# Attention rounds: value products and the next scores as one block on TensorE, after all transposes

### Which function is being tuned?

```
# first block: neighbourhood attention, 8 heads of 64; dilated attention, 3 groups of 4 heads
scores = einsum(q, k) * dh ** -0.5 + bias        # masked
p = softmax(scores)
o = einsum(p, v)
# second block: grouped attention, 16 query heads, 4 key heads, 768 keys
def gqa_attend(q, k, v):
    s = jnp.einsum('bkgqd,bksd->bkgqs', q, k) * (HEAD_DIM_2 ** -0.5)
    p = jax.nn.softmax(s, axis=-1)
    return jnp.einsum('bkgqs,bksd->bkgqd', p, v)
```

### What was edited?

In a round in which there are value products to read and the new pair's `needs` are already met (`joined`), all transposes are made first, with a `yield` behind each group of four as before. Then follow the value products of pair i-3 and the scores of pair i with no `yield` between, then `finish` of pair i-3. Before, the value products stood behind the first group of transposes, and the scores came last, each with a `yield` behind it. A round that isn't joined is as before. In the list of each engine the steps move accordingly: `normed` comes behind the transposes' copies, and `finish` behind the maxima and exponentials of the new scores.

```diff
@@ -836,18 +836,28 @@
             if turn:
                 shares(pairs[i - 2])
             turns = s2(pairs[i - 2]) if turn else iter(())
+            waits = [key for key in (pairs[i][0].get("needs", ()) if i < n and pairs[i][0] is not None else ()) if key not in emitted]
+            joined = read and not waits and i < n and pairs[i][0] is not None
             for _ in turns:
                 yield
-                break
-            if read:
+                if not joined:
+                    break
+            if read and not joined:
                 done = normed(128 * len(pairs[i - 3][0]["sizes"]), *s3(pairs[i - 3]))
                 yield
             yield from turns
+            if joined:
+                done = normed(128 * len(pairs[i - 3][0]["sizes"]), *s3(pairs[i - 3]))
+                s1(pairs[i])
+                if "scored" in pairs[i][1]:
+                    emitted.add(pairs[i][1]["scored"])
             if read:
                 finish(pairs[i - 3][0], *done)
                 if "done" in pairs[i - 3][1]:
                     emitted.add(pairs[i - 3][1]["done"])
-            if i < n and pairs[i][0] is not None:
+            if joined:
+                yield
+            elif i < n and pairs[i][0] is not None:
                 for key in pairs[i][0].get("needs", ()):
                     yield from after(key)
                 s1(pairs[i])
```

### What did one profiled run look like?

One profiled execution on the slowest core, in us unless ns is written; L12 is line 12 of the kernel. 1 busy time (PEld: TensorE's weight loads), 2 busy tenths in 40 slices (PEclk: granted clock), 3 DMA queues, 4 the chain that ended last, 5 costly groups with the idle time before them and its releaser, 6 DMA issues. The chain is left out here.

```text
span 2731.2 us, 38769 instructions
## 1 busy us (share of the span) xinstructions
PE 2599.1 (95%) x15062; PEld 2188.5 (80%) x15062; DVE 1539.2 (56%) x2378; ACT 1091.1 (40%) x1988; POOL 997.5 (37%) x547
## 2 busy tenths in 40 slices
PE   7998999999999899998999999999899998899998
PEld 5776788888888767777888888888788887788887
DVE  5544233787766356567656555555767767622224
ACT  5453433523323455555211212235555555522223
POOL 4345534556544322223333323341222122444444
PEclk9999999999999999999999999999999999999999
DMA  8634123354452100010433433311111211132222
GB/s 311 235 128 153 58 86 103 131 178 161 154 168 88 32 24 24 24 40 29 154 108 108 139 109 121 119 62 55 39 47 55 70 45 35 62 98 96 97 96 77
DMA packets 81461, 267.79 MB, mean 98 GB/s; under 512 B 8704, under 2 KB 16512, under 8 KB 81280
## 3 DMA queue, kind: packets, MB, share of 16 engines
q1 hardware_dynamic: 78944, 259.68, 28.6%
q10 hardware_dynamic: 2048, 4.33, 0.5%
q0 software_dynamic: 288, 1.31, 0.1%
HBM read 260.57 MB, written 4.72 MB: 97 GB/s over the span
## 5 line engine op out<-in xcount | busy, mean ns | idle before, releaser
L2276 POOL TENSOR_TENSOR SLO<-RAW,SHI 128x1024 fp32r<-128x1024 f32 (+1 forms) x290 | 717.0, 2475 | 1056.2 <-ACT SHI L2105 1056.2
L2105 ACT ACTIVATE SHI<-RAW 128x1024 fp32r<-128x1024 f32 (+1 forms) x334 | 345.0, 1037 | 937.5 <-PE PS L2542 934.9
L2540 PE MATMUL PS<-HLh,SHI 128*128 128x512 f32 (+1 forms) x1800 | 703.2, 391 | 7.8 <-DVE HLl L2345 4.7
L2541 PE MATMUL PS<-HLl,SHI 128*128 128x512 f32 (+1 forms) x1800 | 680.7, 378 | 0.0
L2542 PE MATMUL PS<-HLh,SLO 128*128 128x512 f32 (+1 forms) x1800 | 680.4, 378 | 0.0
L2540 PEld LDWEIGHTS PS<-HLh,SHI 128*128 128x128 f32 x1800 | 342.6, 190 | 78.3 <-issue 17.5
L2542 PEld LDWEIGHTS PS<-HLh,SLO 128*128 128x128 f32 x1800 | 342.2, 190 | 63.5
L2541 PEld LDWEIGHTS PS<-HLl,SHI 128*128 128x128 f32 x1800 | 343.3, 191 | 61.1 <-issue 5.6
L2540 PE MATMUL PS<-hh,SHI 128*128 128x512 f32 (+1 forms) x1024 | 365.5, 357 | 3.1 <-POOL hl L2295 2.1
L2542 PE MATMUL PS<-hh,SLO 128*128 128x512 f32 (+1 forms) x1024 | 356.5, 348 | 0.0
L2541 PE MATMUL PS<-hl,SHI 128*128 128x512 f32 (+1 forms) x1024 | 354.9, 347 | 0.0
(11 more groups left out here) (264 smaller groups left out, 3878.0 us busy)
## 6 DMA issues: line engine op xcount, KB each, us to landing
RAW<-in_k_w SPq DMA_DIRECT2D x318, 512.0 KB, 3.5
ADA<-in_k_w SPq DMA_DIRECT2D x132, 512.0 KB, 4.3
early<-in_k_w SPq DMA_DIRECT2D x12, 512.0 KB, 15.2
RAW<-in_k_w SPq DMA_DIRECT2D x16, 256.0 KB, 2.7
XL<-in_xT SPq DMA_DIRECT2D x4, 512.0 KB, 8.2
bi<-in_k_bias SPq DMA_DIRECT2D x16, 128.0 KB, 3.9
out<-XL SPq DMA_DIRECT2D x16, 128.0 KB, 1.8
bi<-in_k_bias SPq DMA_DIRECT2D x8, 192.0 KB, 2.8
```

The source lines that it names most:

```text
L2105: eng.activation(u.hi, u.w, ACT.Copy).then_inc(S["a_hi"], 1)
L2276: eng.tensor_tensor(u.lo, u.w, u.hi.bitcast(F32), ALU.subtract).then_inc(S["g_lo"], 1)
L2540: eng.matmul(st.out, lh, rh, start=st.first and j == 0, stop=False)
L2541: eng.matmul(st.out, lh, rl, start=False, stop=False)
```

### What were the times without the change?

| | |
|---|---|
| median of 3 runs | 2734.46 us (2733.83 to 2734.96) |
| profiled execution, its own time | 2733.0 us |
| its span in the trace | 2731.2 us |
| TensorE matmul busy | 2599.1 us, 95% of the span |
| VectorE busy | 1539.2 us, 56% |
| ScalarE busy | 1091.1 us, 40% |
| GpSimd busy | 997.5 us, 37% |
| granted TensorE clock, mean | 0.986 |

### What was expected?

The prediction took TensorE to set the time: 33 joined rounds times 0.2 us saved 6.6 us, less one for new waits, giving 2729.0 us, a gain of 0.20%, with a range of 2719 to 2740 us.

### What happened to the run time?

The edit cost 1.1% of the run time.

The changed kernel takes 2766.04 us (median of 4 runs, 2764.01 to 2767.44) against 2734.71 us before on the same chip: a ratio of 1.0113, with a 95% interval of 1.0101 to 1.0125. It is slower by about 31 us.

A forecast was written before the change was run, and what follows sets the result against it.

The forecast's parts named there:

- counting only TensorE's own order: Where attention rounds are woven with dense products: nothing computed less, one dense-product cut fewer per joined round, 6.6 us saved.
- 1 us for new waits: Allowance taken off the 6.6 us saving for waits that the new order might bring.
- small waits before: TensorE's waits in the second woven stretch: no releaser there sums to over 4.4 us.
- its stretch: Second stretch of attention rounds woven with dense products; TensorE said to set the time, busy 262.01 of 280 us.
- The sum of 6.6 us saved: Over both attentions' joined rounds: 33 times 0.2 us, all on TensorE as the bounding engine.
- The number of joined rounds: Of 32 rounds in the second attention and 16 in the first, 30 to 35 were counted as joined.
- The number of cuts: Dense products cutting in between value products and scores: one such place fewer per joined round, 33 taken.
- The price of 0.2 us a cut: About 0.1 us slower first dense product after a score or value block, plus 0.09 us empty pipe before scores.
- The way to the other side that was named: Transposes' copies queue behind exponentials and output split; TensorE waits 0.6 us in 33 rounds, 20 us, giving 2748 us.
- The chance of 0.22 for slower: Whole kernel: 0.22 for slower by over 0.2%, beside 0.44 for faster by over 0.2% and 0.34 for within 0.2%.

### Why was the prediction wrong?

**The main cause.** The whole loss is made in the eight joined rounds in which a query tile ends, that is, in which the last value products are made ahead of its output products (in the second attention a query tile is the projection of two heads' queries, used in four rounds). Seven of them are in the second attention, where the lost time lies. With these left unjoined and the other 22 joined, the kernel took 2733.09 us against 2736.19 us before (ratio 0.9991, 0.9982 to 1.0000); with these alone joined it took 2775.63 us (ratio 1.0150). In such a round the last value products of a tile are followed at once by the next scores. What TensorE has to do next, but for the sums of the next query projection's norm, needs ScalarE, VectorE or GpSimd: the rotation product (for the rotary embedding) needs that head norm, the output products need the split of the attention output into its halves, and then their banks need the residual addition. ScalarE and VectorE run their parts of the program in order, and the new scores' maxima and exponentials stand first. In the changed kernel the scores begin at 1071.50 us, their exponentials are made until 1077.6 us, and the rotation product starts at 1079.91 us after 4.92 us of waiting. Five of the seven rounds have such a wait, 24.6 us in sum; a sixth of this kind, of 4.7 us, isn't in a joined round and stands in the kernel before too. In one more of the seven TensorE waits 4.0 us for the output split. In the kernel before, transposes stood between these value products and the next scores; the head norm that the rotation product needs was made in that time, and the output split ahead of the new scores' exponentials. Why the kernel with the eight rounds alone is 10 us slower than the one with all 30 (2766.04 us) stays open.

**Several things hang on the same exponentials, so that one repair shows the next wait.** With dense products put ahead of the rotation product the head norm's five new waits went, the output products waited 31.6 us for the output split, and the kernel took 2782.92 us. With the output split alone moved ahead of the scores it took 2757.19 us. With both it took 2753.14 us, still 16 us over the kernel before beside it, and the next wait was for the bank that VectorE frees behind the maxima (five new waits of 1.7 us). With no round joined, but five query tiles' head norms and rotation products held back until right behind a pair's scores, the kernel took 2757.62 us, 23 us more than before, with nearly the same waits for the head norm (28.4 us in sum against 29.4 us in the changed kernel).

**The clock.** Of the 34.9 us by which the second attention grew, 23.5 us are time in which TensorE isn't busy, and 11.4 us are the same matmuls taking longer. In the 3 us behind a wait of 4.92 us the granted clock was 0.51, that is 1.2 of 2.4 GHz; two products of 512 columns started 0.42 us apart there and 0.24 us apart at full clock. The Trainium skill, page "TensorE: Matmul & The Clock Gate", section "HAM oscillation — how this bites in real kernels", describes a kernel whose waits between groups of matmuls throttle the next group to half clock. The trace agrees with that, 0.51 behind the wait, though the wait here is for ScalarE and VectorE and not for a transfer. That the waits cause the fall was not shown by an experiment of its own: filling them with extra products failed, because the bank that they write came free late. It is borne out by the kernel in which only the 22 other rounds are joined: the waits went, and the stage's clock was 0.99 again, against 0.94 in the changed kernel.

**The step that failed: counting only TensorE's own order.** The prediction added up what changes in TensorE's list and took off 1 us for new waits. In the second attention TensorE was idle for 23.5 us more, and 11.4 us of slower matmuls came with it. The prediction read small waits before (none over 4.4 us in sum in its stretch) as room. Its stretch began at 960 us and so left out the one wait of this kind that the kernel before has, 4.73 us of the rotation product for a head norm, until 933.22 us. The waits were small because the order gave each chain across engines enough TensorE work to hide behind: the norms' sums stood among transposes and ahead of the scores, and the rotation product behind the scores. What had to be asked of each moved step was which chain its old place was covering.

**The sum of 6.6 us saved.** It was 33 joined rounds with one cut less each, at 0.2 us a cut. The number of joined rounds was right (30 to 35 forecast, 30 counted: 23 in the second attention and 7 in the first block's). The number of cuts, places where dense products stand between other blocks, wasn't. In TensorE's instruction list the unbroken groups of dense products fell from 307 to 291, by 16 and not by 33, since the dense products that are kept out between value products and scores go in elsewhere. The price of 0.2 us a cut could not be confirmed. With the 22 harmless rounds joined there are 291 groups too, 16 fewer at 0.2 us would be 3.2 us, and the time fell by 3.1 us; but the interval reaches from 4.9 us to nothing, and the second attention in the trace was no shorter (338.4 against 337.3 us).

**The way to the other side that was named.** It put 0.6 us on each of 33 rounds, 2748 us, by copies of transposes queued behind exponentials. The queue was the right one, and the moved output split was part of it. But the waits for the transposes' copies were 4.5 and 2.9 us in sum. The loss came in few large pieces, five new waits of 4.9 us and one of 4.0 us, the five on a chain that the prediction left out, as it did the effect on the clock. The chance of 0.22 for slower was too low for a change that moves steps in three engines' queues.

### What carries over to other kernels?

Where a program order is shared by all engines, a step on TensorE is also a place in ScalarE's and VectorE's queues. Before two blocks are put together, list what TensorE does right behind them, and for each item what it needs from the other engines and what now stands ahead of that in their queues. If several items need the same engine, moving one shows the next. Treat the rounds in which the next work depends on the round itself apart: here 22 rounds could be joined at no cost and 8 could not.

### What was not expected of the hardware?

Short waits of TensorE, which sets the time here, came with a cost beyond their length. In the second attention 23.5 us more of idle time came with 11.4 us of slower matmuls, and the granted clock stood at 0.51 for about 3 us behind the wait of 4.92 us in the changed kernel. The clock fell behind shorter waits too: in the kernel with dense products ahead of the rotation product and the output split ahead of the scores, the granted clock was 0.50 from 1072.5 to 1075.5 us, behind a wait of 1.73 us. Behind a wait of 3.48 us in the kernel before it stayed at 1.00 (972.4 to 976.4 us). So the length of one wait does not tell whether the clock falls.

At full clock two products of 512 columns start 0.24 us apart (1209.60 and 1209.84 us in the kernel before), at the low level 0.42 us. The Trainium skill, page "TensorE: Matmul & The Clock Gate", section "Wait — 56ns, not 53.3ns?", gives start-to-start times at 512 columns of 426.7 ns at the low level and 215.7 ns at the high one. The trace agrees with the first (0.42 us) and lies a little above the second (0.24 us).
